# Joins of a block triangular inverse as products on parts of the TensorE array, with projection units between them

**Profiler page.** One profiled execution on the slowest core, in us unless ns is written; L12 is line 12 of the kernel. 1 busy time (PEld: TensorE's weight loads), 2 busy tenths in 40 slices (PEclk: granted clock), 3 DMA queues, 4 the chain that ended last, 5 costly groups with the idle time before them and its releaser, 6 DMA issues.

```text
span 1473.3 us, 24459 instructions
## 1 busy us (share of the span) xinstructions
PE 1378.6 (94%) x8198; PEld 1241.0 (84%) x8198; DVE 1014.8 (69%) x2101; ACT 749.7 (51%) x1878; POOL 118.6 (8%) x144
## 2 busy tenths in 40 slices
PE   6899989998999999999999998999999986699997
PEld 3699979987998899789979997998899863588886
DVE  4875877787788678777977797878678855622222
ACT  4635474656556565756374647465546654411110
POOL 3000000100010000000000100010001000311211
PEclk9999999999999899999999999999699998799999
DMA  8231020121111111111111102012102261442440
GB/s 323 75 85 43 16 72 19 46 64 44 30 62 34 44 46 46 34 51 39 46 35 57 46 31 73 19 46 64 43 15 60 111 256 50 126 123 73 126 128 29
DMA packets 95203, 100.48 MB, mean 68 GB/s; under 512 B 4293, under 2 KB 81350, under 8 KB 94058
## 3 DMA queue, kind: packets, MB, share of 16 engines
q1 hardware_dynamic: 92138, 88.38, 19.3%
q0 software_dynamic: 2944, 10.49, 1.8%
HBM read 83.55 MB, written 15.30 MB: 67 GB/s over the span
## 4 chain that ended last, share of the span: by engine, by line
PE 81%; ACT 8%; issue 5%; DVE 4%; DMA 1%; SPq 0%; DVEq 0%; ACTq 0%
PE bank L720 14%; PE bank L722 14%; PE bank L721 14%; PE bank L1025 13%; PE bank L977 2%; PE bank L932 2%; PE bank L888 2%; PE bank L848 2%; PE bank L987 2%; PE bank L995 2%; PE bank L968 2%; PE bank L963 2%; PE bank L810 2%; ACT L1178 1%; ACT arena L1163 1%
## 5 line engine op out<-in xcount | busy, mean ns | idle before, releaser
L720 PE MATMUL bank<-hT_hi,w_hi 128*128 128x384 f32 (+1 forms) x1224 | 439.8, 359 | 3.4 <-DVE hT_lo L1477 3.4
L722 PE MATMUL bank<-hT_hi,w_lo 128*128 128x384 f32 (+1 forms) x1224 | 417.3, 341 | 0.0
L721 PE MATMUL bank<-hT_lo,w_hi 128*128 128x384 f32 (+1 forms) x1224 | 416.9, 341 | 0.0
L720 PEld LDWEIGHTS bank<-hT_hi,w_hi 128*128 128x128 f32 x1224 | 233.6, 191 | 7.3 <-issue 3.2
L721 PEld LDWEIGHTS bank<-hT_lo,w_hi 128*128 128x128 f32 x1224 | 233.9, 191 | 1.2
L722 PEld LDWEIGHTS bank<-hT_hi,w_lo 128*128 128x128 f32 x1224 | 232.8, 190 | 0.0
L1314 ACT ACTIVATE arena<-bank,arena 128x128 f32<-128x128 f32 x272 | 78.4, 368 | 184.2 <-PE bank L977 184.1
L1533 DVE SCALAR_TENSOR_TENSOR arena<-arena 128x1154 f32<-128x1154 f32 x96 | 135.9, 1415 | 3.5 <-DVE arena L1531 1.1
L1025 PE MATMUL bank<-wo_hi,ot_hi 128*128 128x512 f32 x288 | 114.2, 397 | 18.7 <-DVE ot_lo L1851 13.2
L1025 PE MATMUL bank<-wo_lo,ot_hi 128*128 128x512 f32 x288 | 113.4, 394 | 0.0
L1025 PE MATMUL bank<-wo_hi,ot_lo 128*128 128x512 f32 x288 | 113.3, 393 | 0.0
(11 more groups left out here) (233 smaller groups left out, 2373.3 us busy)
## 6 DMA issues: line engine op xcount, KB each, us to landing
w_raw<-w_in SPq DMA_DIRECT2D x51, 512.0 KB, 4.0
arena<-scr_G SPq DMA_DIRECT2D x16, 576.0 KB, 5.0
ot<-scr_o SPq DMA_DIRECT2D x9, 1024.0 KB, 6.7
arena<-x_sample SPq DMA_DIRECT2D x16, 512.0 KB, 7.6
arena<-ada_w SPq DMA_DIRECT2D x8, 1024.0 KB, 16.4
wo<-w_out SPq DMA_DIRECT2D x4, 2048.0 KB, 23.3
scr_o<-arena POOLq DMA_DIRECT2D x8, 576.0 KB, 3.1
scr_o<-arena POOLq DMA_DIRECT2D x8, 512.0 KB, 2.9
```

Source lines behind the costliest of these rows:

```text
L720: pe.matmul(out, w_hi[:, slot, k], hT_hi[:, k, cols], start=first, stop=False)
L721: pe.matmul(out, w_hi[:, slot, k], hT_lo[:, k, cols], start=False, stop=False)
L722: return pe.matmul(out, w_lo[:, slot, k], hT_hi[:, k, cols], start=False, stop=last)
```

**Starting point.**

| what | value |
|---|---|
| median of 3 runs | 1476.86 us (1473.46 to 1478.08) |
| the profiled execution's own time | 1474.92 us |
| its span in the profile | 1473.3 us |
| PE busy | 1378.6 us, 94% |
| DVE busy | 1014.8 us, 69% |
| ACT busy | 749.7 us, 51% |
| mean granted TensorE clock | 0.97 |

**Task.**

```python
proj = h @ w_in                                  # 1152 tokens x 1024 -> q, k, v, z, rx, gate of every head
kk = jnp.einsum('bhncd,bhnsd->bhncs', k * beta[..., None], k) * decay
tmat = jnp.where(strict, kk, 0.0) + jnp.eye(CHUNK)
sol = lax.linalg.triangular_solve(tmat, rhs, left_side=True, lower=True, unit_diagonal=True)
def step(s, xs):                                 # the scan over the chunks
    v_new = u_i - jnp.einsum('bhcd,bhde->bhce', w_i, s)
    o = jnp.einsum('bhcd,bhde->bhce', qd_i, s) + jnp.einsum('bhcs,bhse->bhce', attn_i, v_new)
    s = s * gl_i[..., None, None] + jnp.einsum('bhcd,bhce->bhde', kd_i, v_new)
# RG-LRU of the same block of 128 channels, both directions
r = jax.nn.sigmoid(einsum(xb, w_r) + b_r); i = jax.nn.sigmoid(einsum(xb, w_i) + b_i)
a = jnp.exp(-RG_C * r * jax.nn.softplus(-lam))
bx = jnp.sqrt(-jnp.expm1(2.0 * log_a)) * (i * xf)   # then h = linear_scan(a, bx)
```

**Change tried.** The joins work on 32x32 and 64x64 parts of the array: each product reads and writes only the partitions of its own blocks, so no masks are needed, and all nine chunks of a direction share a bank. They count 36 + 54 products at 32x32 and 18 + 18 at 64x64, instead of 36 + 36 and 18 on full or half weights. Fewer, larger evictions follow (10 instead of 30 on ScalarE, 8 instead of 12 on VectorE). The last 24 projection units (120 to 143) move from `phase_a` into the joins, the scan keeps 36 units instead of 48, and `phase_a` begins with the other 12. Two of the RG gate tiles (10 and 11), the eviction of tile 9 and the second direction's square root, `ix`, `bx` and scan move into later steps of the scan; the second direction's decay gets a buffer of its own (`rates`). The conv of v, two weight splits (`low_w`) and one weight rounding (`high_w`) change places.

```diff
-SCAN_FILLS = [6, 6, 6, 5, 5, 5, 5, 5, 5]
+SCAN_FILLS = [5, 3, 5, 5, 4, 4, 4, 3, 3]
+IN_SCAN = sum(SCAN_FILLS)
@@ TensorE @@
 def phase_a(b, first=False):
                 turn(kT, (2, 3, 4))
+                if not first:
+                    project(IN_SCAN, 48 - IN_SCAN, b)
                 project(48, 3, b)
...
-                project(112, 16, b)
+                project(112, 8, b)
...
                 for i in range(3):
                     gate(i, b)
-                project(128, 16, b)
+            def q32(d, b, first_unit, units):
+                pe.wait_ge(unblocked.sem, unblocked.at(b, d + 1))
+                project(first_unit, units, b - 1)
+                for c in range(NCH):
+                    for n in range(2):
+                        k, r = 2 * n + d, 2 * n + 1 - d
+                        mm = pe.matmul(banks[Q32_BANKS[d][n]][blk(r), BLK * c:BLK * c + BLK], nmat[blk(k), NCH * d + c, blk(r)],
+                                       diagonals(d)[1][blk(k), NCH * d + c, :], start=True, stop=True)
+                        if c == NCH - 1:
+                            mm.then_inc(Q_done.sem, 1)
+            def join32(d, b, first_unit, units):
+                pe.wait_ge(Q_taken.sem, Q_taken.at(b, 2 * d + 2))
+                project(first_unit, units, b - 1)
+                for c in range(NCH):
+                    for n in range(2):
+                        k, r = 2 * n + d, 2 * n + 1 - d
+                        bank, diagonal = banks[JOIN32_BANKS[d][n]], diagonals(d)[0][blk(r), NCH * d + c, :]
+                        mm = pe.matmul(bank[blk(k), BLK * c:BLK * c + BLK], Q32[blk(r), c, :], diagonal, start=True, stop=True)
+                        if n == d:
+                            mm = pe.matmul(bank[blk(r), BLK * c:BLK * c + BLK], diagonal, Q32[blk(r), c, :], start=True, stop=True)
...
+            def q64(d, b, first_unit, units):
+                own, other = HALVES[d], HALVES[1 - d]
+                pe.wait_ge(dZ_taken.sem, dZ_taken.at(b, 3 * d + 3))
+                pe.wait_ge(Zt_placed.sem, Zt_placed.at(b, 2 * d + 2))
+                project(first_unit, units, b - 1)
...
+                        mm = pe.matmul(banks[bank][other, 64 * i:64 * i + 64], nmat[own, m, other], Zt[own, m, own],
...
+            def join64(d, b, first_unit, units):
+                pe.wait_ge(Z_placed.sem, Z_placed.at(b, 4 * d + 4))
+                pe.wait_ge(Q_taken.sem, Q_taken.at(b, 6 + 2 * d))
+                project(first_unit, units, b - 1)
...
+                        mm = pe.matmul(banks[bank][own, 64 * i:64 * i + 64], Q64[other, first + i, :],
+                                       Z[other, NCH * d + first + i, other], start=True, stop=True)
...
 def joins(b, last=False):
-                for level, join in ((0, join32), (1, join64)):
-                    for g in range(7):
...
+                q32(0, b, 120, 2)
+                q32(1, b, 122, 1)
+                later_gate(3, b)
+                join32(0, b, 123, 2)
+                join32(1, b, 125, 1)
+                later_gate(4, b)
+                project(126, 2, b - 1)
+                later_gate(5, b)
+                q64(0, b, 128, 2)
+                q64(1, b, 130, 1)
+                join64(0, b, 131, 2)
+                join64(1, b, 133, 1)
+                project(134, 2, b - 1)
+                later_gate(6, b)
+                project(136, 2, b - 1)
+                later_gate(7, b)
+                project(138, 2, b - 1)
+                later_gate(8, b)
+                project(140, 4, b - 1)
+                later_gate(9, b)
 def scan(b, last=False):
                     fill(1)
+                    if step < 2:
+                        later_gate(10 + step, b)
@@ ScalarE @@
 def joins(b, last=False):
+                place_Zt(0)
+                place_Zt(1)
                 act.wait_ge(rg_u_made.sem, rg_u_made.at(b, 1))
                 take_gate(3, b)
+                take_join32(0)
                 take_gate(4, b)
+                take_join32(1)
+                take_projection(15, b - 1)
                 take_gate(5, b)
                 gain_root(0, b)
+                take_join64(0)
+                take_join64(1)
                 if not last:
                     high_w(0, w_loaded[0].at(b, 1) * 16)
+                take_projection(16, b - 1)
                 act.wait_ge(rg_scanned.sem, rg_scanned.at(b, 3))
+                for i in (6, 7, 8):
+                    take_gate(i, b)
                 decay_of_gate(1, b)
                 decay_squared(1, b)
+                take_projection(17, b - 1)
 def scan(b, last=False):
+                    if step == 0:
+                        act.wait_ge(rg_u_made.sem, rg_u_made.at(b, 2))
+                        take_gate(9, b)
+                        take_gate(10, b)
+                    if step == 1:
+                        take_gate(11, b)
+                        gain_root(1, b)
+                    if step == 2 and not last:
                         high_w(1, w_loaded[1].at(b, 1) * 16)
...
-                    if step == 6 and not last:
-                        high_w(0, w_loaded[0].at(b, 2) * 16)
                 if not last:
+                    high_w(0, w_loaded[0].at(b, 2) * 16)
@@ VectorE @@
 def phase_a(b, first=False):
-                for t in range(4):
-                    conv(3, v_conv, b + 1, t)
                 if not first:
                     mean_o(b)
+                    low_w(0, w_lo_made.at(b, 3))
...
-                low_w(1, w_lo_made.at(b, 4))
...
                 dve.wait_ge(scores_taken.sem, scores_taken.next(b, 28))
+                low_w(1, w_lo_made.at(b, 4))
+                for t in range(4):
+                    conv(3, v_conv, b + 1, t)
 def joins(b, last=False):
+                rg_piece("u", 0, b)
+                dve.wait_ge(unblocked.sem, unblocked.at(b, 2))
+                take_q32(0)
+                take_q32(1)
                 place_Z(0)
+                place_Z(1)
+                take_q64(0)
+                rg_piece("ix", 0, b)
+                take_q64(1)
+                rg_piece("bx", 0, b)
+                rg_piece("scan", 0, b)
...
-            TAPS = [[], [(1, 0)], [(1, 1)], [(1, 2)], [(1, 3)], [(2, 0)], [(2, 1)], [(2, 2)], [(2, 3)]]
+            TAPS = [[], [(1, 0)], [(1, 1)], [], [(1, 2)], [(1, 3)], [(2, 0)], [(2, 1)], [(2, 2), (2, 3)]]
 def background(step):
-                    if step == 0:
+                    if step == 2:
+                        rg_piece("ix", 1, b)
                         rg_piece("bx", 1, b)
+                    if step == 3:
                         rg_piece("scan", 1, b)
...
-                        if step == 1:
+                        if step == 2:
                             low_w(1, w_lo_made.at(b, 2))
-                        if step == 7:
-                            low_w(0, w_lo_made.at(b, 3))
```

More of the change, by code:

```diff
@@ L380, in proj_bank, with gate_bank, blk, diagonals @@
         def proj_bank(n):
-            return banks[(n + (n >= 16)) % 2]
+            return banks[0 if n >= 14 else n % 2]
+        def gate_bank(i):
+            return banks[i % 2 if i < 3 else 1]
+        def blk(q):
+            return slice(BLK * q, BLK * q + BLK)
+        def diagonals(d):
+            return (block_in, block_T) if d else (block_T, block_in)
+        def head_part(d, first=0, n=NCH):
+            return slice(NCH * d + first, NCH * d + first + n)
+        HALVES = (slice(0, 64), slice(64, P))
+        PARTS = ((0, 5), (5, 4))
+        Q32_BANKS = ((2, 4), (3, 5))
+        JOIN32_BANKS = ((6, 7), (2, 4))
+        Q64_BANKS = ((3, 5), (6, 7))
+        JOIN64_BANKS = ((2, 4), (3, 5))
         SCORE_BANKS = (5, 6, 7, 2, 3)
@@ new lines, in q64 @@
+            def q64(d, b, first_unit, units):
[3 more added lines that the diff above has]
+                project(first_unit, units, b - 1)
+                for bank, (first, n) in zip(Q64_BANKS[d], PARTS):
+                    for i in range(n):
+                        m = NCH * d + first + i
+                        mm = pe.matmul(banks[bank][other, 64 * i:64 * i + 64], nmat[own, m, other], Zt[own, m, own],
+                                       start=True, stop=True)
+                    mm.then_inc(Q_done.sem, 1)
@@ new lines, in join64 @@
+            def join64(d, b, first_unit, units):
+                own, other = HALVES[d], HALVES[1 - d]
+                pe.wait_ge(Z_placed.sem, Z_placed.at(b, 4 * d + 4))
+                pe.wait_ge(Q_taken.sem, Q_taken.at(b, 6 + 2 * d))
+                project(first_unit, units, b - 1)
+                for p, (bank, (first, n)) in enumerate(zip(JOIN64_BANKS[d], PARTS)):
+                    for i in range(n):
+                        mm = pe.matmul(banks[bank][own, 64 * i:64 * i + 64], Q64[other, first + i, :],
+                                       Z[other, NCH * d + first + i, other], start=True, stop=True)
+                    mm.then_inc(dZ_done.sem, 1)
@@ L872, in joins @@
                 pe.wait_ge(oz_made.sem, oz_made.prev(b, 4))
```

(63 more changed lines are left out.)

204 lines of the change are left out of this document (52 added, 152 removed).

**Predicted.** TensorE was taken to bound the scan, VectorE the stage ahead, neither TensorE nor ACT alone the joins. 62 + 32 + 47.3 = 141.3 instead of 143.5 us a head, 18 to 20 us less over eight: 1457 us, 8 in 10 between 1428 and 1490.

**Outcome.** The edit cost 4.7% of the run time.

The kernel with the change takes 1550.39 us (median; 1542.66 to 1561.13). The kernel before, run beside it, took 1478.88 us. The ratio is 1.0469, with a 95% interval of 1.043 to 1.0507: slower by 4.7%. The profiled execution took 1549.01 us with a span of 1547.4 us; PE is busy 1357.2 us (88%, before 94%), DVE 1011.8 us (65%), ACT 722.4 us (47%), and the mean granted clock of TensorE is 0.921 (before 0.97).

What follows compares the result with a forecast made beforehand.

Steps and rivals of the forecast that it cites:

- what the scan gives back: In the scan: TensorE work falls by 5 us, about 2.5 us given back for VectorE operations, a weight split and a root.
- The stage ahead was held to stay as it was: From a scan's end to the joins: loses 6.4 us of TensorE work but stays bound by VectorE, no gain, 62 us.
- 143.5 us for a head: Time of a middle head before the change, over stage ahead, joins and scan; forecast to become 141.3 us.
- The joins were costed at full clock: In the joins: 12.7 us of projections, 4.9 of gates, 13.7 of product instructions; with a few waits 32 us.
- The rival on the other side: In the joins: small products still cost 0.08 us each, TensorE bounds them at some 38 us, kernel 1495 us; slower: 0.25.

**Why the forecast of 1457 us was wrong.**

**The main cause.** The change makes the kernel slower, 1550.39 us against 1478.88, because it moves the RG-LRU's second direction behind the joins, into the first steps of the scan. These steps are a serial chain: a solving product on TensorE, the eviction of its rows on ScalarE, the S product on TensorE, the update of S on VectorE, and the next solve. What the change put ahead of a link of this chain on its engine held the link up. In step 0 ScalarE did the decay (tanh, exp, square, 3.9 us) ahead of the first solved rows and took them 2.3 us after the solve had begun, where it had been 0.6 us on the mean. Then TensorE had a gate tile to do ahead of the S product, and that tile waited for ScalarE's eviction of the tile before it in the same bank, which waits for VectorE's `u` and so for the decay. The S product began 4.8 us after the solve instead of 1.2; the rest of the step took 6.2 us as against 6.3. TensorE fell idle, and its granted clock was 0.50 for 6.7 us of this step in one head, where it had been 0.50 for 3.3. In step 2 VectorE reached the update of S 5.6 us after the solve instead of 1.6, behind two operations of the RG-LRU, a weight split and a tap of the convolution.

The runs bear this out. With everything else of the order put back, the joins and the stage ahead of them took what they had taken, and the first four steps 32.8 us instead of 23.3: 9.5 us a head, and that kernel was as slow as this one (1548.34 us). With these pieces and their bank alone changed, on the old joins, the first four steps took 30.4 us, so the new products aren't needed for the loss. With decay, `u` and the late pieces cut to 2 columns, and one rounding a step earlier, the kernel with the change took 1495.96 us: 54 us of the loss were gone, and the scan took 41.6 us instead of 49.1. That kernel leaves out most of this work as well as its waits.

**The step that failed: what the scan gives back.** The forecast took 5 us of work out of the scan, 12 units less and two gate tiles more, and gave back 2.5 for two vector operations, a weight split and a root, so the scan would lose 2.5 us. (A unit is three products of the next head's projection.) It was right about the work: steps 4 to 8 fell from 23.0 to 19.9 us. But steps 0 to 3 rose from 23.3 to 29.2. The give-back was costed by durations, as if only TensorE bounded the scan; it is set by what stands ahead of what. A gate tile was 0.70 us in the sum; in step 0 the S product began 1.9 us after its rows were there, behind one that itself waited for the eviction of the tile before it. Shortening the late evictions, the root, `ix`, `bx` and scan alone gave 0.8 us a head. Shortening the decay and `u` ahead of them as well, which the sum didn't have at all, gave another 3.0 in step 0. Step 2 fell from 8.2 to 5.0 us in the same run, where the rounding came earlier: with only the late pieces short VectorE had waited 2.15 us at the split for that rounding. How much of the gain is the waits' own and how much the full clock that came back with them was not separated.

**The stage ahead was held to stay as it was.** It took 64.0 us instead of 58.3, measured from the last output of the scan to the end of the first transpose, since VectorE got a tap and a split more there and, in one head, waited 6.6 us for ScalarE instead of 3.5. With the old order it was 58.0 us again and the scan 5.3 us longer, so this is an exchange with the scan rather than a loss; the forecast had counted the gain of the twelve moved units in the scan and put the stage ahead at no change. Its 143.5 us for a head were no head's time either: the windows that it added up ran from the scan's last product to 3.3 us behind the next scan's last output, and from output to output this head took 139.4 us (140.5 on the mean).

**The joins were costed at full clock.** Their sum had 0.05 us for a 32x32 product instruction, 0.065 for a 64x64 one and 32 us in all. The 0.05 stood in no row; 36 of 32x32 took 1.10 us at half clock and 0.69 at full, 0.031 and 0.019 us each. The 64x64 ones took 0.066, as forecast. The Trainium skill says in "TensorEngine Tiling (Array Packing)", under Key Properties, that different parts of the array work independently, with their weight loads and products in parallel; the trace agrees: an instruction of 64 columns on the whole array took 0.10 us, half the columns alone would make that 0.05, and the 32 columns on a part took 0.019. But the units moved into the joins had kept TensorE busy in front of them. Now it was idle for 8.12 us there, its granted clock was 0.50 for the next 23.7 us, a gate tile took 1.58 us instead of 0.70, and the joins took 34.6 us. With useless products in that gap they ran at full clock and took about 28.5 us from the end of these products, below the forecast's 32. "TensorE: Matmul & The Clock Gate" of the Trainium skill, under What's actually happening, names the two levels, 1.2 and 2.4 GHz, and an idle array as what brings the lower one; the rows agree, with 0.50 after the idle stretch and 1.00 before it. The clock took the joins' gain and isn't the main cause: with those useless products the first scan step still took 11.1 us.

**A term of the last head was missing.** Loads that need a buffer freed by the last projection group start later, since this group is made in the joins now: a wait of 13.0 us, once. With the units put back ahead of the joins it was gone.

**The rival on the other side had the sign and not the reason.** It gave 1495 us if small products still cost 0.08 us each and the joins 38 us; by the forecast's own sum that would be 3.8 us a head more, some 1507 us. The 32x32 ones cost 0.019 to 0.031 us, and the kernel was slower by the scan.

**What stays open.** The joins kept the full clock and began on time in one head: in the first, the useless products ended with the first transpose, and the joins took 28.8 us instead of 32.9. Whether this can be had in all heads, and what it would give the whole kernel, wasn't tried; in six heads the useless products began late and delayed the joins. A second bank for the moved gate tiles wasn't tried either.

**What to carry to other kernels.**

Work moved into a serial chain costs what it holds up there: for each moved piece, list what stands behind it on its engine and which of that the chain needs next, and do it for what the piece waits for too, a bank or a buffer that it shares included. When work is taken from a stage where it covered a wait of TensorE, cost the next stage at the granted clock that follows the idle stretch as well. Compare stages from one event to the same event and step by step, since the scan's total, 2.8 us longer, hid that its later steps became shorter and two of its first much longer.

**What the runs showed of the hardware.**

TensorE's granted clock stayed at 0.50 for 23.7 us after 8.12 us of idleness, although it was busy 17.71 us of them with small products, gate tiles and units. The same joins, begun at 1.00 behind the useless products, kept 1.00 for 28.30 us (busy 26.77): for most of the joins the same work ran at either level, at the one that it began at. In joins without the units, these put back ahead of them, the clock was 0.59 on the mean (busy 29.89 of 36.00 us), though TensorE had no long idle stretch ahead of them.

A product instruction of 32 columns on a 32x32 part took 0.019 us at full clock in a row of 36; one of 64 columns on the whole array took 0.10 us.

The 45 extra products at the head of the joins began late in six of the eight heads: the profile shows 2.8 to 3.3 us of idle time ahead of the first of them and 1.9 to 2.4 us behind the first few, put to "issue", that is, to nothing that it shows. What the engine did in that time no run shows.
